# Gate grid stored in 16 KB runs, gate tiles asked for by ScalarE, gating products on GpSimd, and a first adaLN cut in two

## The chip, the core and the metric

The kernel runs on one NeuronCore of a Trainium2 chip. Its engines are TensorE (PE in the profile, its weight loads PEld), VectorE (DVE), ScalarE (ACT), GpSimd (POOL) and SyncE (SP), each with an instruction queue of its own; they meet on semaphores. Transfers are asked for by SP, ACT or POOL and carried by 16 DMA engines. The metric is the device time of one launch in microseconds, the median of the runs.

## The reference, cut to what matters

```python
def reference(x, c, ...):                       # x: 512 tokens x 1024, c: 1 x 1024, two layers
    cond = jax.nn.silu(c)
    for l in range(2):
        mod = cond @ ada_w[l] + ada_b[l]        # 1024 x 6144: "adaLN", six rows of 1024
        sh1, sc1, g1, sh2, sc2, g2 = jnp.split(mod, 6, axis=-1)
        h = modulate(x, norm_mix_g[l], sh1, sc1)
        ...                                     # l = 0: conv + RWKV mixer; l = 1: attention
        x = x + g1[:, None, :] * y
        h = modulate(x, norm_ffn_g[l], sh2, sc2)
        x = x + g2[:, None, :] * peer(h, peer_w_q[l], peer_subkeys[l], peer_u[l], peer_v[l])
    return rms_norm(x, final_g)

def peer(h, w_q, subkeys, u_tab, v_tab):        # 8 heads, 16 experts of 16384 for each
    ...                                         # e: 128 expert numbers a token, gate: softmax of their scores
    act = jax.nn.gelu(jnp.einsum('thkd,td->thk', u_tab[e], hb), approximate=False) * gate
    return jnp.einsum('thk,thkd->td', act, v_tab[e])
```

All is float32. The first mixer needs only sh1 and sc1 of `mod` at its start; g1, sh2, sc2 and g2 are first read at its end and later.

## The kernel before

The whole trunk is one program of blocks written out by hand, one after the other, with a barrier between them. Every engine runs its own code in order, and a `wait_ge` holds all that stands behind it on that engine.

**Start.** `setup` asks for c, the first weights of `ada_w[0]` and the bias row, which it spreads over 128 partitions into `core.mod`. `first_adaln` multiplies `cond` with 12 chunks of 512 columns (2 MB each) in a ring of two (`weight_stream`), and DVE adds each product to `core.mod` (L326). Then come the norm, and `even_in`: PE multiplies the input projection, 23 groups of 16 matmuls (L287), ACT evacuates it (L473), and DVE computes the causal convolution (L487 to L494) once the first two chunks are there and their sigmoid is done. POOL only clears a pad (L481). The next block (`conv_and_decays`) starts when all five engines are through.

**PEER layer** (`peer_mix`, once for each of the two layers). Tokens of blocks 0 and 1 are GATHERED: for each of the 256 slots (128 a block), POOL fetches one row of 8 KB (u and v halves) for each of the 128 tokens by an indirect DMA (L1933), DVE takes the dot product with the u half (L1972), ACT makes the weight (L2095, L2098), and DVE adds the weighted v half (L1961). Slots go in pairs: 128 pairs. There are 8 buffers for slots, and a buffer is free after L1961 (`uv_free`). Tokens of blocks 2 and 3 are DENSE: their gates are laid out as a grid of 16384 experts by 256 tokens (`gate_grid` in HBM), built by PE from one-hot rows in 64 groups (L2199), evacuated by ACT into two staging tiles (L2088), and stored by SP in 8 chunks of 32 tokens (L1867), each 2 MB in runs of 128 B. Then a loop over 128 expert tiles follows, n = 0 to 127: PE makes the hidden products of tile n+14 (L2211), ACT its gelu (L2113), DVE multiplies tile n by its gates (L2027, 128x256), and PE multiplies the result with the v rows of the tile (L2239). Tile weights come by SP: u 512 KB (L1862) and v 512 KB (L1899) a tile, gates 512 KB for four tiles (L1894) in runs of 1 KB, all in one queue.

**What sets the order in the loop.** DVE takes, for each n: gating of n, dots of pair n+2, values of pair n+1; and after pairs 8, 24, 40, ... 104 also `choose`, the selection of the next 32 slots (some 18 us in L1624 to L1710). ACT takes, for each n: gelu of tile n+14, weights of pair n+2. PE takes hidden n+14, then tile n, which waits for `gated`. Before the loop, DVE ends with `choose(0)` and POOL waits for it to fetch the first slot; SP waits until the last chunk of the grid has landed (`stored`) and then asks for the first gate tiles.

```python
            for n in range(E_TILES):                                     # DVE, L2024 on
                dve.wait_ge(g_read, n + 1)
                dve.wait_ge(gate_loaded[n // GATE_GROUP % 2], 16 * (n // GATE_GROUP // 2 + 1))
                dve.tensor_tensor(w_tile(n), w_tile(n), gate_tiles[...][:, n % GATE_GROUP, :], ALU.mult).then_inc(gated, 1)
                for p in plan[n]:
                    pair(p)
                    due(p)
```

Of the kernel before, what the change touches and what calls it, by code (L numbers as in the profile page):

```python
# [28 lines left out]
P = 128  # L29
# [26 lines left out]
FAR = -1e30  # L56


class Core:


    def __init__(self, nc, stack, A):
# [12 lines left out]
        self.cond = self.sb("cond", [P, KD, P])  # L75
        self.rows = self.sb("c_rows", [P, 1, P])
# [41 lines left out]
def setup(core, stream):  # L118
# [4 lines left out]
    core.bias_loaded = core.sem("bias_loaded")  # L123
    with nc.Block() as block:
        @block.sync
        def _(sp):
            sp.dma_start(core.rows[0:KD, 0, :], A["c"].rearrange("a (k p) -> (a k) p", p=P)).then_inc(c_loaded, 16)
            stream.start(sp)
            sp.dma_start(core.mod[:, :, :].rearrange("p a b -> p (a b)"), row(A["ada_b"][0]))\
              .then_inc(core.bias_loaded, 16)  # L130
            sp.wait_ge(c_loaded, 16)

        @block.gpsimd
        def _(pool):
# [5 lines left out]
            pool.wait_ge(ident_steps, 2)  # L140

# [160 lines left out]
def first_adaln(core, stream):  # L302
# [4 lines left out]
    column = core.small[:, 0:KD]  # L307
# [150 lines left out]
def even_in(core, stream, par, tap):  # L458
# [7 lines left out]
    sig, padded = core.sem("conv_sig"), core.sem("conv_padded")  # L466

# [621 lines left out]
def rwkv_output(core, par, stream):  # L1089
# [8 lines left out]
    var_ready, root, normed, turned = (core.sem("o_" + n) for n in ("var_ready", "root", "normed", "turned"))  # L1098

    with nc.Block() as block:  # L1100
        block.sync(stream.start)

# [45 lines left out]
def even_mixer(core, w_in, own, columns, par, tap):  # L1148
# [3 lines left out]
    even_in(core, w_in, par, tap)  # L1152
# [595 lines left out]
def peer_mix(core, l, w_q, keysT, late, u_ring):  # L1748
# [31 lines left out]
    gate_tiles = [core.mod[:, V_RING, :].rearrange("p (n t) -> p n t", n=GATE_GROUP),  # L1780
                  core.cond[:, :, :].rearrange("p a b -> p (a b)").rearrange("p (n t) -> p n t", n=GATE_GROUP)]
# [30 lines left out]
    CHUNK_GROUPS = BLOCK_BUILDS // QUARTERS  # L1812

# [41 lines left out]
    with nc.Block() as block:  # L1855
        @block.sync
        def _(sp):
# [452 lines left out]
```

## Time and profile before

| | us |
|---|---|
| median of 3 runs | 3913.49 |
| lowest, highest | 3911.65, 3916.99 |
| profiled execution, own time | 3924.61 |
| its span | 3922.8 |
| busy PE, DVE, POOL, ACT | 3212.6, 2545.4, 1146.7, 659.1 |

The profile is of one execution, 11 us above the median; sums are made against its own time. A busy share is an average over stages with different limits, so the profile is read by stage: a table of windows first, then the waits in one window, then single instructions in order of time. In a line of the timeline the first number is the start, the second the duration, and the bracket tells how long the engine stood idle before it and what ended that.

### The profile page before, as it was taken

To read this page: it belongs to the slowest core of one execution; us is meant where nothing else is said; L and a number is where in the kernel's file an instruction comes from. 1 tells how busy PE (TensorE), PEld (TensorE's weight loads), DVE (VectorE), ACT (ScalarE), POOL (GpSimd) and SP (SyncE) were. 2 spreads that over 40 slices of the span, in tenths; PEclk is the share of its full clock that TensorE was granted. 3 is DMA by queue.
4 is the path that set the end of the run, shared out by engine and by line. 5 is a ranking of instruction groups with operands and counts; after the bars stand their busy time and mean duration, and the time that the engine had idled before them with its cause. 6 is when DMAs were issued, how large, how long until landed. Compare 5 with 4: busy or idle time off the path is not lost. (4 is left out here: it accounts for less than half of the span.)

```text
span 3922.8 us, 42416 instructions
## 1 busy us (share of the span) xinstructions
PE 3212.6 (82%) x14355; PEld 2101.7 (54%) x14355; DVE 2545.4 (65%) x4818; ACT 659.1 (17%) x1706; POOL 1146.7 (29%) x893
## 2 busy tenths in 40 slices
PE   8899777986588887888877977788488888988885
PEld 3343673876355555555533455577355555555552
DVE  0186762796678767867872055487586677678676
ACT  0103000144111111111111132124211111111111
POOL 0001000093334343434430000047243333433342
PEclk9899898998789999999988998899789999999997
DMA  7316012069999999999992101218999999999996
GB/s 272 125 39 238 27 45 106 4 97 120 379 383 379 372 410 377 374 408 374 381 386 102 64 2 43 109 22 130 203 381 413 368 381 372 414 374 376 399 370 262
DMA packets 497996, 988.85 MB, mean 252 GB/s; under 512 B 281756, under 2 KB 316246, under 8 KB 432014
## 3 DMA queue, kind: packets, MB, share of 16 engines
q1 hardware_dynamic: 424046, 449.57, 35.9%
q0 software_dynamic: 73760, 536.91, 33.3%
q8 instruction: 100, 1.64, 0.2%
q14 instruction: 90, 0.74, 0.1%
HBM read 950.72 MB, written 35.68 MB: 251 GB/s over the span
## 5 line engine op out<-in xcount | busy, mean ns | idle before, releaser
L1933 POOL DMA_INDIRECT pages<-in_uv,pages x512 | 828.3, 1618 | 1330.1 <-DVEq L1963 1197.2
L2211 PE MATMUL banks<-h_chan,u_ring 128*128 128x256 f32 x4096 | 991.8, 398 | 195.2 <-DMA u_ring<-in_uT 145.9
L2211 PEld LDWEIGHTS banks<-h_chan,u_ring 128*128 128x128 f32 x4096 | 816.0, 201 | 431.3 <-DMA u_ring<-in_uT 193.9
L1961 DVE SCALAR_TENSOR_TENSOR gain_row<-pages,gain_row 128x1024 f32<-128x1024 f32 x508 | 652.6, 1285 | 269.9 <-ACTq L2100 223.5
L1972 DVE CUSTOM_DVE_ANT_0 pages<-pages,h_tok 128x1024 f32<-128x1024 f32 x512 | 609.1, 1221 | 83.2 <-DMA pages<-in_uv,pages 82.9
L2239 PE MATMUL banks<-mod_rows,h_tok 128*128 128x512 f32 x1024 | 497.0, 632 | 170.3 <-DVE h_tok L2027 170.3
L2239 PE MATMUL banks<-mod_rows,h_chan 128*128 128x512 f32 x1024 | 477.0, 611 | 32.3 <-DVE h_chan L2027 19.8
L2239 PEld LDWEIGHTS banks<-mod_rows,h_tok 128*128 128x128 f32 x1024 | 206.9, 205 | 394.2 <-issue 389.1
L1921 POOL TENSOR_SCALAR mod_rows<-c_rows,mod_rows 128x128 f32<-128x128 f32 x320 | 285.0, 908 | 287.4 <-ACTq L2080 213.1
L2239 PEld LDWEIGHTS banks<-mod_rows,h_chan 128*128 128x128 f32 x1024 | 200.1, 197 | 243.1 <-issue 221.6
L273 PE MATMUL banks<-pages,h_chan 128*128 128x512 f32 x640 | 280.2, 601 | 13.1 <-DVEq L239 11.2
L2163 PE MATMUL banks<-h_chan,pages 128*128 128x256 f32 x1024 | 231.8, 387 | 2.0 <-ACTq L2047 2.0
L2199 PE MATMUL banks<-mod_rows 128*128 128x128 f32 x1024 | 147.7, 306 | 88.3 <-POOL mod_rows L1921 54.9
L273 PEld LDWEIGHTS banks<-pages,h_chan 128*128 128x128 f32 x640 | 123.4, 193 | 168.1 <-issue 165.9
L2163 PEld LDWEIGHTS banks<-h_chan,pages 128*128 128x128 f32 x1024 | 197.4, 195 | 28.9 <-issue 2.7
L2113 ACT ACTIVATE h_chan<-banks 128x256 f32<-128x256 f32 x128 | 49.0, 383 | 902.7 <-PE banks L2211 902.5
L2199 PEld LDWEIGHTS banks<-mod_rows 128*128 128x128 f32 x1024 | 141.1, 219 | 98.8 <-issue 84.8
L287 PE MATMUL banks<-h_chan,pages 128*128 128x512 f32 (+1 forms) x368 | 161.0, 601 | 1.3 <-ACTq L239 1.3
L1851 DVE TENSOR_TENSOR mod_rows<-c_rows,mod_rows 128x1024 f32<-128x1024 f32 x88 | 108.0, 1227 | 74.8 <-PE banks L2199 47.9
L2113 ACT ACTIVATE h_tok<-banks 128x256 f32<-128x256 f32 x128 | 49.0, 383 | 598.0 <-PE banks L2211 597.9
L2088 ACT COPY pages<-banks 128x512 f32<-128x512 f32 x128 | 127.2, 1059 | 125.2 <-PE banks L2199 124.8
L2098 ACT ACTIVATE pages<-pages 128x1 f32<-128x1 f32 x512 | 123.1, 287 | 19.2 <-issue 0.4
(276 smaller groups left out, 2653.4 us busy)
## 6 DMA issues: line engine op xcount, KB each, us to landing
u_ring<-in_uT SPq DMA_DIRECT2D x256, 512.0 KB, 14.8
mod_rows<-in_uv SPq DMA_DIRECT2D x256, 512.0 KB, 17.6
pages<-in_ada_w SPq DMA_DIRECT2D x24, 2048.0 KB, 8.1
gate_grid<-pages SPq DMA_DIRECT2D x16, 2048.0 KB, 13.8
pages<-in_peer_w_q SPq DMA_DIRECT2D x8, 2048.0 KB, 14.8
mod_rows<-gate_grid SPq DMA_DIRECT2D x32, 512.0 KB, 22.3
cond<-gate_grid SPq DMA_DIRECT2D x32, 512.0 KB, 18.2
pages<-in_diff_w_qkv SPq DMA_DIRECT2D x6, 2048.0 KB, 8.0
```

What stands on the lines that cost most here:

```text
L273: last = pe.matmul(core.psum[:, TB * s + b, 0:width], lhs[:, k, b * P:(b + 1) * P], wring[:, s, k, 0:width], start=(k == 0), stop=(k == KD ...
L287: last = pe.matmul(core.psum[0:m, TB * s + j, :], wring[:, s, k, j * P:j * P + m], rhs[:, k, :], start=(k == 0), stop=(k == KD - 1))
L1921: last = pool.tensor_scalar(hot_second[:, t % HOT_RING, :], columns, by_slot[:, 1, t:t + 1], None, ALU.is_equal)
L1933: pool.indirect_dma_start(uv[s], None, uv_tab, bass.IndirectOffsetOnAxis(ap=experts[:, slot:slot + 1], axis=0))\
L1961: dve.scalar_tensor_tensor(acc[:, :], v_row, weight[:, slot:slot + 1], acc[:, :], ALU.mult, ALU.add)
L1972: dve.tensor_tensor_reduce(out=row_u, in0=row_u, in1=core.h[:, GATHERED[slot // SLOTS], :], scale=1.0, scalar=0.0, op0=ALU.mult, op1=ALU.a ...
L2088: act.copy(stage[chunk % 2][:, :, at:at + BUILD].rearrange("p i t -> p t i"), core.psum[:, g % 2, :].rearrange("p (t i) -> p t i", t=BUILD ...
L2098: act.activation(weight[:, slot:slot + 1], dots[:, slot:slot + 1], ACT.Copy, scale=gates[:, slot:slot + 1])
L2163: last = pe.matmul(core.psum[:, 2 + j % Q_BANKS, 0:SPLIT], w_q.chunks[:, c, d, j * P:(j + 1) * P], core.hT[:, d, tokens], start=(d == 0), ...
L2199: last = pe.matmul(core.psum[:, g % 2, i * P:(i + 1) * P], hot_second[:, s, :], hot_first[:, s, :], start=True, stop=True)
L2211: last = pe.matmul(core.psum[:, 4 + i % G_RING, 0:DT], u_tiles[:, i % U_RING, d, :], core.hT[:, d, SPLIT:S], start=(d == 0), stop=(d == KD ...
L2239: last = pe.matmul(core.psum[:, 2 * b + half, :], w_tile(n)[:, b * P:(b + 1) * P], v_tiles[:, n % V_RING, half * COLS:(half + 1) * COLS], ...
```

## The change

1. `setup` and `first_adaln` handle only the first 2048 of the 6144 columns of adaLN (4 chunks instead of 12; the spread bias row is 1 MB instead of 3 MB). The other rows of `core.mod` are cleared by POOL, and their bias goes into partition 0 alone.
2. In `even_in` the other 4096 columns are taken in 16 pieces of 256 (1 MB each, runs of 1 KB, all asked for by POOL): pieces 0 to 7 by DVE ahead of the convolution, 8 products-and-adds each, pieces 8 to 15 by POOL, one product of 2048 elements a partition and four adds each. Both leave sums over k that still stand spread over the partitions.
3. In `rwkv_output` PE adds these over the partitions with a matrix of ones (8 matmuls), and ACT copies the sums back into `core.mod`.
4. The gate grid in HBM becomes (chunk, partition, tile, 32 tokens): a store is 16 KB in one run for each partition, a load of four tiles has runs of 512 B.
5. The first two gate loads are asked for by SP, all others by ACT, between its other steps.
6. The gating product moves from DVE to POOL, four tiles ahead in the loop: after the first 8 fetches POOL gates tiles 0 to 3, then for each n gates tile n+4 and fetches two slots.

```diff
@@ setup / trunk
-            sp.dma_start(core.mod[:, :, :].rearrange("p a b -> p (a b)"), row(A["ada_b"][0]))\
+            sp.dma_start(core.mod[:, 0:2, :].rearrange("p a b -> p (a b)"), row(A["ada_b"][0][0:EARLY_COLS]))\
               .then_inc(core.bias_loaded, 16)
+            sp.wait_ge(zeroed, 1)
+            sp.dma_start(core.mod[0:1, 2:6, :].rearrange("p a b -> p (a b)"), A["ada_b"][0][EARLY_COLS:].unsqueeze(0))\
+              .then_inc(core.bias_first, 16)
...
-        core.gate_grid = nc.dram_tensor("gate_grid", (EXPERTS, DT), F32, kind="Internal").ap()
-        ada0 = Stream(core, "ada0", A["ada_w"][0])
+        core.gate_grid = nc.dram_tensor("gate_grid", (DT // CHUNK, P, KEYS, CHUNK), F32, kind="Internal").ap()
+        ada0 = Stream(core, "ada0", A["ada_w"][0][:, 0:EARLY_COLS])
@@ even_in: GpSimd
             pool.memset(u[:, :, 0:PAD], 0.0).then_inc(padded, 1)
...
+            load_piece(0)
+            load_piece(1)
+            load_piece(PIECES // 2)
+            pool.wait_ge(core.bias_first, 16)
+            for n in range(PIECES // 2):
+                if n + 2 < PIECES // 2:
+                    pool.wait_ge(piece_used, n + 1)
+                    load_piece(n + 2)
+                pool.wait_ge(piece_loaded[2], 16 * (n + 1))
+                pool.tensor_tensor(own_piece, own_piece, over(core.cond_column, [P, KD, PIECE], 2), ALU.mult)
...
+                if m + 1 < PIECES:
+                    load_piece(m + 1)
@@ even_in: VectorE
+            for n in range(PIECES // 2):
+                dve.wait_ge(piece_loaded[n % 2], 16 * (n // 2 + 1))
+                part = partial[:, n * PIECE:(n + 1) * PIECE]
+                for k in range(KD):
+                    dve.scalar_tensor_tensor(part, pieces[:, n % 2, k, :], core.cond_column[:, k:k + 1], part,
+                                             ALU.mult, ALU.add)
+                    last = dve.drain()
+                last.then_inc(piece_used, 1)
             dve.wait_ge(sig, 1)
@@ rwkv_output
+            for n in range(sums):
+                if n >= 4:
+                    pe.wait_ge(sum_read, n - 3)
+                pe.matmul(core.psum[:, 4 + n % 4, :], ones, partial[:, n, :], start=True, stop=True).then_inc(summed, 1)
             pe.wait_ge(normed, 1)
@@ peer_mix
+    def load_gates(engine, group):
+        engine.dma_start(gate_tiles[group % 2].rearrange("p (c n) -> p c n", c=DT // CHUNK),
+                         grid[:, :, group * GATE_GROUP:(group + 1) * GATE_GROUP, :].rearrange("c p i t -> p c (i t)"))\
+              .then_inc(gate_loaded[group % 2], 16)
...
-                sp.dma_start(grid.rearrange("(n p) t -> p n t", p=P)[:, :, n * CHUNK:(n + 1) * CHUNK],
-                             stage[n % 2]).then_inc(stored[n % 2], 16)
+                sp.dma_start(grid[n], stage[n % 2]).then_inc(stored[n % 2], 16)
@@ peer_mix: GpSimd
+            for slot in range(UV_SLOTS):
+                fetch(slot)
+            for n in range(GATE_GROUP):
+                gate(pool, n)
+            for n in range(E_TILES):
+                if n + GATE_GROUP < E_TILES:
+                    gate(pool, n + GATE_GROUP)
+                for slot in range(UV_SLOTS + n * PAIR, UV_SLOTS + (n + 1) * PAIR):
+                    if slot < len(GATHERED) * SLOTS:
+                        fetch(slot)
@@ peer_mix: VectorE
-                dve.wait_ge(g_read, n + 1)
-                dve.wait_ge(gate_loaded[n // GATE_GROUP % 2], 16 * (n // GATE_GROUP // 2 + 1))
-                dve.tensor_tensor(w_tile(n), w_tile(n), gate_tiles[n // GATE_GROUP % 2][:, n % GATE_GROUP, :], ALU.mult)\
-                   .then_inc(gated, 1)
@@ peer_mix: ScalarE
+                if n % GATE_GROUP == 0 and n + 2 * GATE_GROUP < E_TILES:
+                    act.wait_ge(gated, n + GATE_GROUP)
+                    load_gates(act, n // GATE_GROUP + 2)
```

GpSimd's queue in `even_in`, before (the pad is all it has there; `own_piece` below is its own buffer, `h_tok` holds DVE's two pieces):

```order
L481 MEMSET pages 128x4x30
L208 UNCONDITIONAL_BRANCH
```

and now, to the end of the first of eight rounds and the start of the second:

```order
L497 MEMSET pages 128x4x30
L502 DMA h_tok<-in_ada_w 128x8x256 x2
L502 DMA own_piece<-in_ada_w 128x8x256
L502 DMA h_tok<-in_ada_w 128x8x256 [waits piece_used,bias_first]
L513 ISA
L513 TENSOR_TENSOR own_piece<-own_piece,small 128x2048 [waits piece_loaded2]
L516 TENSOR_TENSOR own_piece<-own_piece 128x1024
L516 TENSOR_TENSOR own_piece<-own_piece 128x512
L516 TENSOR_TENSOR own_piece<-own_piece 128x256
L521 TENSOR_TENSOR mod_rows<-mod_rows,own_piece 128x256
L502 DMA own_piece<-in_ada_w 128x8x256
L502 DMA h_tok<-in_ada_w 128x8x256 [waits piece_used]
```

DVE's pieces are asked for from inside GpSimd's rounds: the last one (the eighth) stands at the head of the sixth round, behind five rounds of products.

GpSimd's queue at the start of the dense loop, before (`experts` rows into `pages`, all 256 slots in one go):

```order
L1921 TENSOR_SCALAR mod_rows<-c_rows,mod_rows 128x128 x160
L1933 DMA pages<-in_uv,pages 128x2048 x256
```

and now:

```order
L1998 TENSOR_SCALAR mod_rows<-c_rows,mod_rows 128x128 x160
L2011 DMA pages<-in_uv,pages 128x2048 x8
L1895 TENSOR_TENSOR h_tok<-h_tok,mod_rows 128x256 x4
L1895 TENSOR_TENSOR h_tok<-h_tok,cond 128x256
L2011 DMA pages<-in_uv,pages 128x2048 x2
L1895 TENSOR_TENSOR h_tok<-h_tok,cond 128x256
L2011 DMA pages<-in_uv,pages 128x2048 x2
```

A gating product stands ahead of every two fetches. Tile n+4 is gated once the slots of pair n-1 are free, where DVE gated it only after the dots of pair n+5.

## Rows read from the trace of the kernel before

**Rows 1.** Windows by stage: start:end, length, busy us (instructions), granted clock, DMA share, GB/s.

```profile
132.00:296.00 164.00, 161.20 (x369) 69.88 (x370) 86.38 (x125) 15.31 (x26) 0.56 (x4) 0.98 0.13 46
...
990.00:2072.00 1082.00, 896.70 (x2848) 566.72 (x2848) 789.11 (x1364) 141.28 (x521) 415.33 (x256) 0.91 0.95 381
...
2813.00:3897.00 1084.00, 902.30 (x2848) 571.22 (x2848) 788.75 (x1361) 141.09 (x521) 412.92 (x256) 0.91 0.95 381
```

**Rows 2.** Windows, same columns: a full one, and two inside layer 0's second `choose`.

```profile
1000.00:1010.00 10.00, 5.75 (x16) 4.44 (x16) 3.50 (x5) 0.68 (x3) 0.54 (x1) 0.76 1.01 419
1214.00:1219.00 5.00, 0.00 (x0) 0.00 (x0) 3.88 (x9) 0.39 (x2) 0.00 (x0) 0.75 1.01 401
1219.00:1227.00 8.00, 6.55 (x16) 3.65 (x17) 7.24 (x12) 2.19 (x5) 2.40 (x2) 0.73 0.08 27
```

**Rows 3.** Timeline of PE at the first two `choose` of layer 0's loop.

```profile
1084.87 6.31 PE L2239 MATMUL banks<-mod_rows,h_tok 128*128 128x512 f32 x8 [15.72 <-DVE h_tok L2027]
...
1220.45 5.09 PE L2239 MATMUL banks<-mod_rows,h_tok 128*128 128x512 f32 x8 [8.90 <-DVE h_tok L2027]
```

**Rows 4.** Waits of PE, 1000:2072, then 2813:3897: total us, times, longest.

```profile
PE banks L2239 <- DVE h_tok L2027: 84.1, 11, 15.7
PE banks L2211 <- DMA u_ring<-in_uT: 75.0, 29, 7.8
...
PE banks L2239 <- DVE h_tok L2027: 86.2, 11, 18.0
```

**Rows 5.** Timeline of DVE: the ends of chunks 4 and 12 of adaLN.

```profile
46.84 0.69 DVE L326 TENSOR_TENSOR mod_rows<-banks,mod_rows 128x512 f32 x1 [6.18 <-PE banks L296]
...
110.81 0.69 DVE L326 TENSOR_TENSOR mod_rows<-banks,mod_rows 128x512 f32 x1 [6.29 <-PE banks L296]
```

**Rows 6.** Timeline of `even_in` on PE and DVE, and PE's first row after it.

```profile
132.50 160.96 PE L287 MATMUL banks<-h_chan,pages 128*128 128x512 f32 x368 [1.31 <-ACTq L239]
...
195.85 2.29 DVE L487 TENSOR_TENSOR pages<-pages 128x2048 f32<-128x2048 f32 x1 [64.14 <-ACT pages L476]
...
206.26 78.70 DVE L494 SCALAR_TENSOR_TENSOR pages<-pages,even_cols 128x512 f32<-128x512 f32 x112 [0.48 <-issue]
...
295.77 3.70 PE L737 MATMUL banks<-pages 128*128 128x512 f32 x8 [2.30 <-POOLq L605]
```

**Rows 7.** GpSimd's only products of two operands (line L621): ns min/median/max.

```profile
L621 POOL TENSOR_TENSOR later_row<-later_row,later_bias x12: 1249/1254/1799, 320.1 to 408.6; 1x512 f32<-1x512 f32 x12
```

**Rows 8.** Timeline around one of them: GpSimd, and DVE ahead of it and beside it.

```profile
319.19 0.69 DVE L502 TENSOR_TENSOR h_tok<-pages 128x511 f32<-128x511 f32 x1
...
320.09 1.80 POOL L621 TENSOR_TENSOR later_row<-later_row,later_bias 1x512 f32<-1x512 f32 x1 [22.61 <-ACT later_row L634]
...
320.69 1.75 DVE L502 TENSOR_TENSOR h_tok<-pages 32x511 f32<-32x511 f32 x1
```

**Rows 9.** Transfers (page, part 6): what, queue, times, KB each, median us to landing.

```profile
pages<-in_ada_w SPq DMA_DIRECT2D x24, 2048.0 KB, 8.1
gate_grid<-pages SPq DMA_DIRECT2D x16, 2048.0 KB, 13.8
...
mod_rows<-gate_grid SPq DMA_DIRECT2D x32, 512.0 KB, 22.3
...
pages<-in_hyb_w_in SPq DMA_DIRECT2D x1, 1152.0 KB, 5.4
```

**Rows 10.** Timeline of SP at the last store of the grid in layer 0.

```profile
976.34 0.36 SPq L1867 DMA_DIRECT2D gate_grid<-pages  x1
990.66 0.36 SPq L1894 DMA_DIRECT2D mod_rows<-gate_grid  x1
```

**Rows 11.** Timeline of GpSimd: its first fetch in layer 0, and one in the loop.

```profile
990.68 1.17 POOL L1933 DMA_INDIRECT pages<-in_uv,pages  x1 [25.44 <-DVEq L1701]
...
1035.78 1.92 POOL L1933 DMA_INDIRECT pages<-in_uv,pages  x1 [2.16 <-DVEq L1963]
```

**Rows 12.** Timeline of PE: the last tiles of layer 0's loop.

```profile
2063.09 8.75 PE L2239 MATMUL banks<-mod_rows,h_chan 128*128 128x512 f32 x16 [3.81 <-DVE h_chan L2027]
```

More of the change, by code:

```diff
@@ L56 @@
 FAR = -1e30
+EARLY_COLS = 2 * D
+PIECE = 256
 class Core:
@@ L466, in even_in @@
     sig, padded = core.sem("conv_sig"), core.sem("conv_padded")
+    ada_w = core.A["ada_w"][0][:, EARLY_COLS:].rearrange("(k p) n -> p k n", p=P)
+    pieces = core.h[:, :, :].rearrange("p a (b n) -> p (a b) n", n=PIECE).rearrange("p (s k) n -> p s k n", s=2)
+    partial = core.mod[:, 2:6, :].rearrange("p a b -> p (a b)")
+    piece_loaded, piece_used = [core.sem(f"piece_loaded{s}") for s in range(3)], core.sem("piece_used")
+    PIECES = 4 * D // PIECE
+    own_piece = piece_room[:, :].rearrange("p (k n) -> p k n", k=KD)
     def evacuate(act, c, s, width):
@@ L481, in _, with load_piece @@
             pool.memset(u[:, :, 0:PAD], 0.0).then_inc(padded, 1)
+            def load_piece(n):
+                slot = 2 if n >= PIECES // 2 else n % 2
+                buffer = own_piece if slot == 2 else pieces[:, slot, :, :]
+                pool.dma_start(buffer, ada_w[:, :, n * PIECE:(n + 1) * PIECE]).then_inc(piece_loaded[slot], 16)
+            load_piece(0)
[8 more added lines that the diff above has]
+                pool.tensor_tensor(own_piece, own_piece, over(core.cond_column, [P, KD, PIECE], 2), ALU.mult)
+                pool.drain()
+                for half in (KD // 2, KD // 4, KD // 8):
+                    pool.tensor_tensor(own_piece[:, 0:half, :], own_piece[:, 0:half, :], own_piece[:, half:2 * half, :],
+                                       ALU.add)
+                    pool.drain()
+                m = PIECES // 2 + n
+                part = partial[:, m * PIECE:(m + 1) * PIECE]
+                pool.tensor_tensor(part, part, own_piece[:, 0, :], ALU.add)
+                pool.drain()
+                if m + 1 < PIECES:
+                    load_piece(m + 1)
         @block.vector
         def _(dve):
+            dve.wait_ge(core.bias_first, 16)
+            for n in range(PIECES // 2):
[6 more added lines that the diff above has]
+                last.then_inc(piece_used, 1)
             dve.wait_ge(sig, 1)
@@ L1097, in rwkv_output, with _ @@
     g, bonus = core.tiles(Y_G), core.tiles(Y_BONUS)
-    var_ready, root, normed, turned = (core.sem("o_" + n) for n in ("var_ready", "root", "normed", "turned"))
+    var_ready, root, normed, turned, ones_set, summed, sum_read = (
+        core.sem("o_" + n) for n in ("var_ready", "root", "normed", "turned", "ones_set", "summed", "sum_read"))
+    ones = core.page(T_V)[:, 0:P]
+    partial = core.mod[:, 2:6, :].rearrange("p a (b n) -> p (a b) n", n=COLS)
+    sums = 4 * D // COLS
     with nc.Block() as block:
         block.sync(stream.start)
+        @block.gpsimd
+        def _(pool):
+            pool.memset(ones, 1.0)
+            pool.drain().then_inc(ones_set, 1)
         @block.vector
@@ L1151, in even_mixer @@
     columns.finish()
-    even_in(core, w_in, par, tap)
+    with core.nc.sbuf_tensor("own_piece", [P, KD * PIECE], F32) as piece_room:
+        even_in(core, w_in, par, tap, piece_room)
     f = Factors(core, own)
@@ L1888, in _ @@
                 sp.wait_ge(s, 16 * (DT // CHUNK // 2))
+            for group in range(2):
+                load_gates(sp, group)
             for n in range(E_TILES):
-                if n % GATE_GROUP == 0:
-                    group = n // GATE_GROUP
-                    if group >= 2:
-                        sp.wait_ge(gated, (group - 1) * GATE_GROUP)
-                    sp.dma_start(gate_tiles[group % 2],
-                                 grid[n * P:(n + GATE_GROUP) * P, :].rearrange("(n p) t -> p n t", p=P))\
-                      .then_inc(gate_loaded[group % 2], 16)
                 if n >= V_RING:
@@ L1923, in _, with fetch @@
                 last.then_inc(hot_b, 1)
-            for slot in range(len(GATHERED) * SLOTS):
+            def fetch(slot):
                 s = slot % UV_SLOTS
```

23 lines of the change are left out of this document (18 added, 5 removed).

## The prediction, made before the changed kernel ran

> **What bounds the kernel now.** I read the table of windows by stage first. The two dense loops take 1082 and 1084 of 3922.8 us, and in both the DMA engines are busy for 0.95 of the time at 381 GB/s, while PE works 897, DVE 789 and POOL 415 us [rows 1]. One step of such a loop moves u and v tiles (512 KB each), a quarter of a gate load (128 KB) and two gathered slots (2 MB): 3.28 MB. At the 419 GB/s of a full window [rows 2] that is 7.8 us; a step takes 1082/128 = 8.45 us. The loop is bound by transfers, so a faster engine gains only where transfers pause. They pause at one place: in layer 0's second `choose` the share is 1.01 for the first 5 us and 0.08 in the 8 us after [rows 2]. I then ask who stands still. PE stands 15.7 us at the first `choose`, 8.9 at the second, both times for L2027, the gating product behind `choose` in DVE's queue [rows 3]; over a loop this wait costs 84.1 us in 11 places in layer 0, 86.2 in layer 1 [rows 4]. Without PE no v buffer comes free, without DVE's L1961 no slot, so both kinds of transfer stop. PE's 29 waits for u tiles (75.0 us) are the DMA bound itself.
>
> The start and `even_in` bound otherwise: adaLN goes by chunks (2 MB of weights, some 8 us each) until 111.5 us [rows 5]; `even_in` is PE's 161 us without a gap, while DVE stands 64.1 us ahead of its convolution and is done at 206.26 + 78.70 = 284.96, PE at 293.5 [rows 6].
>
> **Part 1, adaLN.** *Removed:* eight chunks, 110.81 - 46.84 = 64.0 us [rows 5], and some 2 us of a bias row that is spread with 1 MB for 3 in the same queue: -66. POOL's clearing runs under the loads; SP's wait for it holds only a short row that nobody needs before `even_in`: 0.
>
> *Added in `even_in`.* The block had no DMA to speak of (0.13, 46 GB/s [rows 1]), so 16 MB there are hidden. Who computes is not: DVE's pieces are asked for from POOL's queue, and the eighth stands behind five rounds of POOL. A round is products and adds of 2048 + 1024 + 512 + 256 + 256 = 4096 elements. POOL's nearest rows take 1.254 us for 512 [rows 7]: 8 x 1.25 = 10.0 us. Its own next piece comes only after the last add: 1 MB, from the 1152 KB of [rows 9] in 5.4 us, say 5, and 1 us for issue: 16 us. By the clock of before the first round ends at about 153, four more at 217, the eighth piece lands at 224, and DVE's eight operations on 256 columns (3.4 us), one of them held behind a POOL product of 2048 elements (5 us), end near 232. The convolution starts there and not at 195.85, and takes 89.1 us. POOL's last rounds lie beside it, and here rows warn: a DVE product that takes 0.69 us alone takes 1.75 when a POOL product runs beside it [rows 8]. Two rounds' products of 10 us then hold DVE for 20: 232 + 89 + 20 = 341, while the block ended by PE near 295.5 [rows 6]. Cost +46. Bounds: with 13 us a round (loads in 3) and no holding +8; 16 us and no holding +21 to 23; 20 us (products half as fast again) and holding +66. I take +46, since [rows 8] is a row of this kernel and shows the holding.
>
> The rule behind this is in the Trainium skill, "SBUF — State Buffer", section "SBUF: two separate sides": the port pair shared by DVE and GpSimd is an exclusive lock for a whole instruction, against a DVE operation with two SBUF inputs too. By that rule, with which the 1.75 for 0.69 us agrees, the term is the +46 above; without it it would be +22. It speaks against this change.
>
> *Moved to the end of the mixer:* eight matmuls of PE and eight copies of ACT. Four matmuls wait for copies, which stand behind the square root; some 0.7 us each (as the adds of 512 columns in [rows 5]): +4, bounds 0 to 6. PE stands still near 45 us at the end of `even_in` and restarts at a lower clock: the stretches of [rows 2] show 0.73 to 0.76 after pauses against 0.98 in `even_in` [rows 1]; 16 us of work at that ratio cost some 4: +4, bounds 0 to 6.
>
> Sum: -66 + 46 + 8 = **-12** (bounds -50 to +10).
>
> **Part 2, the dense loops, for each layer.** *Store.* The last chunk of the grid is issued at 976.34, and SP asks for gates at 990.66, 14.3 us later [rows 10]; POOL's first fetch, 990.68, waits for DVE's choice [rows 11], so it doesn't move. Stores of 2 MB take 13.8 us in 128-byte runs, weights of the same size in 2 KB runs 8.1 [rows 9]. With 16 KB runs SP gets free 6 us earlier and v and gates start under the choice: -6 (bounds 0 to -9). In the build itself ACT waits for PE and not for the store: nothing.
>
> *Gates no longer behind `choose`.* Gating moves to POOL, which stands four tiles ahead, so PE goes on through a `choose` with tiles whose transfers run meanwhile. The waits of PE at the seven `choose` are 15.7, 8.9, 9.1, 9.1, 8.7, 8.8 and 8.8 us, in sum 69 of the 84.1 (the first two in [rows 3], the sum in [rows 4]). At 897/128 = 7 us of PE a tile [rows 1] this is 10 tiles, and each frees 1 MB of u and v: 2.5 us at 419 GB/s. So 25 us of pauses get filled. The pauses total 7 x 7.5 = 52 us, which is the upper bound; the lower is 0, if PE meets its limit at once: its hidden tiles come through ACT, whose gelu of tile n+14 stands behind the weights of pair n+2, which need DVE's dots. The gathers, two thirds of the bytes, stop in `choose` as before, therefore I take **-25**.
>
> *Tail:* the last tile waited 3.81 us for DVE and ran 8.75 [rows 12]; gates ready ahead: -4 (bounds 0 to -8).
>
> *Added:* gate loads of 512 KB now in runs of 512 B. The two sizes of run in [rows 9] differ by 13.8 - 8.1 = 5.7 us for 15360 more runs, 0.37 ns a run; a layer has 16384 more: +6 (bounds 0 to +12). The Trainium skill, "DMA: Bandwidth & Descriptors", section Specifications, has full line rate from runs of 512 B on; by it this would be 0; no row here has a run of 512 B.
>
> *At nothing:* DVE loses 128 products; it works 789 of 1082 us and isn't the bound. POOL gains 128 products of 256 elements, 0.6 us each by [rows 7] and up to 1.8 when held by DVE, beside two fetches of 1.9 [rows 11]: at most 5.6 in 8.3 us. POOL's queue puts fetches behind `gate(n+4)`; as PE's hidden tiles are 14 ahead, its operand is there unless a gate load is late. A gate load has three steps (25 us) until POOL stands, and four gathers in flight cover 16 us more; it lands in 22.3 now [rows 9]. ACT pays an issue each four steps of its 141 us in 1082 [rows 1].
>
> Sum a layer: -6 - 25 - 4 + 6 = **-29**, both layers **-58**.
>
> **Total** -12 - 58 = -70: of the profiled 3924.6 us, 3854.6 are left. The median stood 11.1 under the profiled time: **3843**.
>
> **Rivals.**
> (A) *The pauses vanish wholly and nothing holds DVE.* With `choose` the only work between dots, DVE is relieved and catches up: -6 - 52 - 8 + 0 = -66 a layer, part 1 -66 + 21 + 8 = -37. Total -169: **3744**. For it: DVE has 290 us of slack a loop [rows 1]. Against: [rows 8].
> (B) *PE is already at its lead when `choose` comes.* PE then stops a tile later, for u or for ACT. -4 a layer, part 1 -12: -20, **3893**. For it: u waits of 75 us show that PE isn't far behind its transfers [rows 4].
> (C) *Slower: POOL stands for a gate load with the fetches behind it.* Place: `gate(n+4)` for each fourth n. 512-byte runs, beside 8 KB rows in another queue, get a smaller share; the point is 25 + 16 = 41 us from issue to landing, against 22.3 now. Beyond, each group of four pays the excess: at 43 us 30 groups pay 2 us, +60 a layer. -70 + 120 = +50: **3963**. Against: it needs nearly twice the landing time.
> (D) *The store isn't faster in 16 KB runs*, because HBM or 16 engines set its 13.8 us. The change then doesn't do there what it says: +12, 3855, inside the forecast's range.
>
> **How the numbers follow.** Forecast with its own spread (3800 to 3885; D in it) 0.52; A 0.18; B 0.16; C, with other delays of POOL, 0.14. A measurement of this kernel tells about 0.2% (8 us) from no change. Faster: the forecast, A, nearly all of B, less the far end where the part 1 bound and no gain in the loop meet: 0.80; same 0.04; slower 0.16. The range takes in A's 3744 and B's 3893, each with a little beyond it, 3740 to 3905, and leaves out C and the far sides of A and B.
>
> **What would show it.** Last product of adaLN near 46 us; the first convolution row of DVE near 165 (232 less 66) and PE's idle after `even_in` near 45 us, with DVE rows longer beside POOL's. The 2 MB store in 8 us and not 14. In a `choose`: PE at work for a further 9 us or so, DMA share there well above 0.08, and no wait of PE for POOL's gating beyond 2 us; the 84 us row near 15. Gate loads in 20 to 30 us. Wrong would be: POOL idle for gates in the loop (C); PE's wait of some 8 us kept but named ACT or DMA (B); a loop of 1020 us (A); or a convolution that starts by 150.

## The result and the profile after

| | us |
|---|---|
| median after, 4 runs (lowest, highest) | 3847.12 (3844.68, 3859.21) |
| median before, 4 runs beside them | 3915.24 |
| ratio, 95% interval | 0.9831 (0.9806 to 0.9855) |
| profiled execution after, own time and span | 3848.61, 3846.8 |
| profiled execution before, own time and span | 3924.61, 3922.8 |

The change makes the kernel 1.7% faster. The forecast was 3843 (-70 by the profiled execution); the profiles stand 76.0 us apart, the medians 68.1. First the start and `even_in`, from DVE's and PE's timeline:

```profile
41.76 0.69 DVE L335 TENSOR_TENSOR mod_rows<-banks,mod_rows 128x512 f32 x1 [6.18 <-PE banks L305]
...
164.01 8.49 DVE L533 SCALAR_TENSOR_TENSOR mod_rows<-h_tok,small,mod_rows 128x256 f32<-128x256 f32 x8 [7.35 <-DMA h_tok<-in_ada_w]
172.68 2.29 DVE L539 TENSOR_TENSOR pages<-pages 128x2048 f32<-128x2048 f32 x1 [0.19 <-issue]
...
177.04 98.72 DVE L546 SCALAR_TENSOR_TENSOR pages<-pages,even_cols 128x512 f32<-128x512 f32 x120
```

```profile
64.58 160.77 PE L296 MATMUL banks<-h_chan,pages 128*128 128x512 f32 x368 [1.32 <-ACTq L248]
276.33 6.09 PE L789 MATMUL banks<-pages 128*128 128x512 f32 x8 [50.98 <-POOLq L657]
```

The last adaLN product stands at 41.76 where it stood at 110.81 [rows 5]: -69.1. From there to the next block's first matmul it was 295.77 - 110.81 = 185.0 us [rows 5, 6], now 276.33 - 41.76 = 234.6: +49.6. The convolution starts at 172.68 and takes 103 us (89 before), and PE stands 51.0 us at the block's end. One round of GpSimd:

```profile
145.29 3.60 POOL L513 TENSOR_TENSOR own_piece<-own_piece,small 128x2048 f32<-128x2048 f32 x1 [4.20 <-DMA own_piece<-in_ada_w]
149.21 4.62 POOL L516 TENSOR_TENSOR own_piece<-own_piece 128x1024 f32<-128x1024 f32 x3 [0.32 <-issue]
153.98 0.72 POOL L521 TENSOR_TENSOR mod_rows<-mod_rows,own_piece 128x256 f32<-128x256 f32 x1
...
156.19 0.88 POOL L502 DMA_DIRECT2D h_tok<-in_ada_w  x1
```

8.9 us of products, 4.2 us of waiting for its own piece, and only behind both the request for DVE's. From this block to the first PEER layer the program takes 2.8 us longer than before (662.12 - 276.33 against 678.78 - 295.77). So part 1 gave -69.1 + 49.6 + 2.8 = -16.7 us.

The dense loops, from the first fetch to the last value: 1063.6 and 1061.6 us, where they took 1088.8 and 1091.5. Their windows (columns as in [rows 1]), and the waits of layer 0's loop (total us, times, longest):

```profile
971.00:2036.00 1065.00, 872.16 (x2848) 553.45 (x2848) 781.83 (x1241) 152.54 (x521) 489.75 (x384) 0.92 0.97 388
2767.00:3829.00 1062.00, 871.60 (x2848) 553.82 (x2848) 780.80 (x1240) 152.37 (x520) 486.70 (x384) 0.92 0.97 387
```

```profile
DVE pages L2061 <- DMA pages<-in_uv,pages: 220.2, 128, 8.1
PE banks L2299 <- ACT h_tok L2198: 115.2, 7, 17.8
POOL h_chan L1895 <- DMA cond<-gate_grid: 50.4, 8, 7.0
POOL h_chan L1895 <- DMA mod_rows<-gate_grid: 46.1, 8, 6.8
POOL h_tok L1895 <- DMA cond<-gate_grid: 41.6, 7, 7.4
PE banks L2327 <- POOL h_chan L1895: 18.3, 6, 9.3
```

The 84.1 us of PE for DVE's gating [rows 4] are gone, but in their place stands a longer wait: 115.2 us in seven places, the seven `choose`, for ACT's gelu (L2198). ACT's queue shows why: behind each `choose` it makes the exponentials of the chosen scores (L2158), and it waits for them 17.8 us with its gelus behind.

```profile
1337.17 0.23 ACT L2158 ACTIVATE pages<-pages 128x32 f32<-128x32 f32 x1 [17.82 <-DVEq L1771]
...
1338.71 0.38 ACT L2198 ACTIVATE h_tok<-banks 128x256 f32<-128x256 f32 x1
...
1341.58 0.37 ACTq L1885 DMA_DIRECT2D mod_rows<-gate_grid  x1
```

The third `choose` of layer 0 is the yardstick for all kernels below. DVE takes up its dots again at 1356.6 before and at 1338.3 now; the two windows of each kernel are the 16 us that end some 2 us before this moment, and the 10 us around it in which transfers pause. Before, then after:

```profile
1338.70:1354.70 16.00, 9.04 (x34) 6.12 (x33) 14.23 (x59) 2.24 (x5) 0.94 (x1) 0.95 1.02 408
1354.70:1364.70 10.00, 7.86 (x22) 4.81 (x23) 8.79 (x17) 2.58 (x6) 3.36 (x2) 0.74 0.18 48
```

```profile
1320.30:1336.30 16.00, 1.77 (x5) 0.47 (x3) 14.57 (x61) 0.00 (x0) 2.19 (x3) 0.67 1.02 412
1336.30:1346.30 10.00, 7.06 (x21) 5.20 (x22) 8.65 (x17) 3.17 (x8) 3.61 (x3) 0.68 0.49 152
```

PE works 1.8 of the 16 us where it worked 9.0, and yet the transfers' share in the 10 us is 0.49 where it was 0.18: the pause shrank from 8.2 to 5.1 us. With the same window at every `choose`, the seven pauses of layers 0 and 1 sum to 51.6 and 51.4 us before and to 33.4 and 34.8 now: 18 and 17 of the 25 and 30 us by which the loops are shorter. One pause lost 2.5 us on average, the third somewhat more. Shorter windows within it, before and then after:

```profile
1356.60:1360.70 4.10, 3.86 (x6) 1.86 (x7) 3.86 (x7) 1.12 (x5) 0.01 (x1) 0.60 0.00 0
```

```profile
1341.60:1344.90 3.30, 3.30 (x13) 2.61 (x12) 3.02 (x5) 0.38 (x1) 2.23 (x2) 0.83 0.55 157
```

Before, nothing moves until GpSimd asks for the next slot, at 1360.69. Now the first transfer of the pause is the gate load that ACT asks for at 1341.58: 157 GB/s for 3.3 us are just its 512 KB, and 0.55 of 3.3 us are 1.8 of the 3.1 us. The other 1.3 us lie at the pause's start: the transfers ended some 1.6 us ahead of DVE's dots before (a share of 0.39 in the 2.6 us ahead of them) and end 0.2 us ahead of them now (0.65 in the last 1.3 us, 0.07 in the next 3.3). The gating product that stood right ahead of the dots (0.4 us) is part of that; about 1 us stays open.

Ahead of the loop and at its end (timelines of SP and of DVE, then the row of DVE before that answers to it):

```profile
957.63 0.32 SPq L1950 DMA_DIRECT2D gate_grid<-pages  x1
964.01 0.37 SPq L1885 DMA_DIRECT2D mod_rows<-gate_grid  x1
```

```profile
2027.60 1.23 DVE L2124 TENSOR_TENSOR banks<-banks,mod_rows 128x1024 f32<-128x1024 f32 x1
```

```profile
2071.87 1.23 DVE L2039 TENSOR_TENSOR banks<-banks,mod_rows 128x1024 f32<-128x1024 f32 x1 [8.60 <-PE banks L2239]
```

SP asks for gates 6.4 us after the last store (14.3 before, [rows 10]), and DVE's wait of 8.6 us for PE's last tile is gone.

```profile
gate_grid<-pages SPq DMA_DIRECT2D x16, 2048.0 KB, 6.3
mod_rows<-gate_grid ACTq DMA_DIRECT2D x30, 512.0 KB, 30.6
cond<-gate_grid ACTq DMA_DIRECT2D x30, 512.0 KB, 34.3
```

In the transfers (as [rows 9]) a store lands in 6.3 us for 13.8, a gate load in 30.6 to 34.3 for 18.2 to 22.3.

### The profile page after: what moved, and what is told of

The parts are those of the page before. It is cut to its first block and busy times, and to the rows that moved or that the text cites. A ratio compares the mean times of both kernels' runs of the same rounds, so it can differ in the third digit from the quotient of the medians.

```text
span 3846.8 us, 42298 instructions
## 1 busy us (share of the span) xinstructions
PE 3109.2 (81%) x14243; PEld 2050.6 (53%) x14243; DVE 2582.6 (67%) x4618; ACT 686.5 (18%) x1714; POOL 1381.5 (36%) x1207
## 3 DMA queue, kind: packets, MB, share of 16 engines
q0 software_dynamic: 78112, 553.68, 35.4%
q10 hardware_dynamic: 62400, 31.46, 2.8%
## 5 line engine op out<-in xcount | busy, mean ns | idle before, releaser
L2299 PE MATMUL banks<-h_chan,u_ring 128*128 128x256 f32 x4096 | 972.4, 392 | 308.8 <-ACT h_tok L2198 234.3
L2299 PEld LDWEIGHTS banks<-h_chan,u_ring 128*128 128x128 f32 x4096 | 798.7, 197 | 544.5 <-issue 352.2
L2011 POOL DMA_INDIRECT pages<-in_uv,pages x512 | 730.8, 1427 | 868.4 <-DVEq L2052 730.5
L2061 DVE CUSTOM_DVE_ANT_0 pages<-pages,h_tok 128x1024 f32<-128x1024 f32 x512 | 637.5, 1255 | 468.8 <-DMA pages<-in_uv,pages 439.8
L2050 DVE SCALAR_TENSOR_TENSOR gain_row<-pages,gain_row 128x1024 f32<-128x1024 f32 x508 | 680.3, 1339 | 61.8 <-issue 1.9
L2327 PE MATMUL banks<-mod_rows,h_tok 128*128 128x512 f32 x1024 | 466.3, 599 | 20.5 <-POOL h_tok L1895 20.5
L2180 ACT ACTIVATE pages<-pages 128x2 f32<-128x2 f32 x256 | 52.1, 203 | 1473.1 <-DVEq L2063 1473.1
L2327 PEld LDWEIGHTS banks<-mod_rows,h_tok 128*128 128x128 f32 x1024 | 195.9, 192 | 222.9 <-issue 217.0
L1934 DVE TENSOR_TENSOR mod_rows<-c_rows,mod_rows 128x1024 f32<-128x1024 f32 x88 | 108.0, 1227 | 69.1 <-PE banks L2287 44.3
L296 PEld LDWEIGHTS banks<-h_chan,pages 128*128 128x128 f32 (+1 forms) x368 | 69.4, 189 | 92.2 <-issue 90.4
## 6 DMA issues: line engine op xcount, KB each, us to landing
mod_rows<-gate_grid ACTq DMA_DIRECT2D x30, 512.0 KB, 30.6
cond<-gate_grid ACTq DMA_DIRECT2D x30, 512.0 KB, 34.3
```

The costliest lines, as they stand in the source:

```text
L296: last = pe.matmul(core.psum[0:m, TB * s + j, :], wring[:, s, k, j * P:j * P + m], rhs[:, k, :], start=(k == 0), stop=(k == KD - 1))
L2011: pool.indirect_dma_start(uv[s], None, uv_tab, bass.IndirectOffsetOnAxis(ap=experts[:, slot:slot + 1], axis=0))\
L2050: dve.scalar_tensor_tensor(acc[:, :], v_row, weight[:, slot:slot + 1], acc[:, :], ALU.mult, ALU.add)
L2061: dve.tensor_tensor_reduce(out=row_u, in0=row_u, in1=core.h[:, GATHERED[slot // SLOTS], :], scale=1.0, scalar=0.0, op0=ALU.mult, op1=ALU.a ...
L2299: last = pe.matmul(core.psum[:, 4 + i % G_RING, 0:DT], u_tiles[:, i % U_RING, d, :], core.hT[:, d, SPLIT:S], start=(d == 0), stop=(d == KD ...
L2327: last = pe.matmul(core.psum[:, 2 * b + half, :], w_tile(n)[:, b * P:(b + 1) * P], v_tiles[:, n % V_RING, half * COLS:(half + 1) * COLS], ...
```

## The experiments

All start from the changed kernel but `e8_dense_only`; each was timed beside the kernel before.

| run | median us | ratio to before | third pause, us | seven pauses, layers 0 and 1, us |
|---|---|---|---|---|
| the kernel before | 3915.2 | 1 | 8.2 | 51.6, 51.4 |
| the change | 3847.1 | 0.9831 | 5.1 | 33.4, 34.8 |
| e1_vector_all | 3813.5 | 0.9738 | | 35.9, 33.9 |
| e2_requests_first | 3833.2 | 0.9784 | | 36.2, 35.0 |
| e3_gating_vector | 3965.2 | 1.0124 | 8.3 | 59.2, 59.9 |
| e4_gates_sync | 3890.9 | 0.9931 | 7.5 | 53.5, 55.0 |
| e5_grid_128B | 3855.5 | 0.9839 | 6.3 | 35.4, 36.6 |
| e6_gelu_ahead | 3817.4 | 0.9742 | 2.8 | 12.6, 9.9 |
| e8_dense_only | 3868.0 | 0.9868 | | 35.2, 35.1 |
| e9_lead_one | 3852.2 | 0.9835 | 4.3 | 30.3, 30.2 |
| e10_sync_early | 3810.2 | 0.9714 | 3.1 | 20.9, 16.4 |
| e11_vector_act | 3874.7 | 0.9890 | 6.0 | 41.9, 42.7 |
| c1_vector_and_gelu | 3780.4 | 0.9645 | 2.0 | 10.7, 12.1 |
| c2_all_three | 3854.2 | 0.9847 | 4.2 | 28.7, 29.9 |

A pause is 10 us times one less the transfers' share, in the 10 us around the moment in which DVE takes up its dots behind a `choose`. The intervals of the ratios are 0.0013 to 0.0025 to either side, so a difference of under some 10 us between the change and a run isn't clear of noise.

### Who adds the adaLN pieces: e1_vector_all, e2_requests_first

```diff
 e1: GpSimd only asks, DVE adds all 16 pieces from three buffers
-            for n in range(PIECES // 2):
...
+            for n in range(3, PIECES):
+                pool.wait_ge(piece_used, n - 2)
+                load_piece(n)
 e2: all requests for DVE's pieces stand ahead of the first round
+            for n in range(PIECES // 2 - 2):
+                pool.wait_ge(piece_used, n + 1)
+                load_piece(n + 2)
```

> The changed kernel with all 16 adaLN pieces of even_in added up by DVE (three buffers), GpSimd only asks for them. Theory 1 (the convolution starts late because DVE's pieces are asked for from inside GpSimd's rounds, and GpSimd's products hold DVE during the convolution): DVE needs 3.5 us a piece, 16 x 3.5 = 56 us from 72.4, so the convolution starts near 129 instead of 172.7, takes 89 and not 103 us, ends near 218, under PE's end at 225.4. The next block starts near 228 instead of 276.3: -48, a time near 3799. Rival (the transfers of the pieces set the pace, 5.1 us each as the changed kernel's own pieces took from request to first product): 82 us, convolution from 154 to 243, -31, a time near 3816.

> The changed kernel with all requests for DVE's eight pieces ahead of GpSimd's first round; the eight rounds of GpSimd stay as they are. The theory that GpSimd's two-operand operations hold DVE's: DVE's pieces end near 105, the convolution starts with the sigmoid near 128, but then some six rounds of 9 to 10 us lie beside it instead of two, it takes 89 + 6 x 9 = 143 us and ends near 271, 5 us ahead of now: a time near 3842. Rival (only the place of the requests in GpSimd's queue matters, holding costs no more than the 14 us seen now): convolution 128 to 231, a time near 3803.

DVE's convolution in e1, then in e2:

```profile
146.56 2.29 DVE L524 TENSOR_TENSOR pages<-pages 128x2048 f32<-128x2048 f32 x1 [0.19 <-issue]
...
150.93 84.31 DVE L531 SCALAR_TENSOR_TENSOR pages<-pages,even_cols 128x512 f32<-128x512 f32 x120
```

```profile
126.20 4.48 DVE L539 TENSOR_TENSOR pages<-pages 128x2048 f32<-128x2048 f32 x1 [7.25 <-ACT pages L492]
...
134.35 127.76 DVE L546 SCALAR_TENSOR_TENSOR pages<-pages,even_cols 128x512 f32<-128x512 f32 x120
```

e1 gained 34 us, not 48: a piece takes DVE 4.5 us and not 3.5, so the convolution starts at 146.6, not at 129; it then takes 88.7 us, and the next block starts at 235.8. The time lies 14 us above the theory's 3799 and close to the rival's 3816, but the rival's cause (transfers of 5.1 us a piece) is not there: DVE waited for a piece only twice after the first, 1.2 and 1.0 us. In e2 the convolution starts as soon as the sigmoid is there, at 126.2, but some seven rounds of GpSimd lie beside it, and it takes 135.9 us instead of 88.7: 47 us for seven rounds of 9.9 us of products. So 46 us of earlier start gave 14 us in the end. The rival, by which the place of the requests is all, fell (3803 expected, 3833 measured); the theory was 9 us too dear: seven rounds at 7 us, and not six at 9. In e2's first lines a DVE product of 2048 elements takes 4.48 us where it takes 2.29 alone.

### Who gates, and who asks for gates: e3, e4, e10, e11, e9

```diff
 e4: gate loads back in SP's queue, at the old place
-  (ACT)        act.wait_ge(gated, n + GATE_GROUP); load_gates(act, n // GATE_GROUP + 2)
+  (SP)  if n % GATE_GROUP == 0 and n >= 2 * GATE_GROUP:
+            sp.wait_ge(gated, n - GATE_GROUP); load_gates(sp, n // GATE_GROUP)
 e3: as e4, and DVE gates tile n at its old place; GpSimd no longer gates
 e10: as e4, but one group earlier
+  (SP)  if n % GATE_GROUP == 0 and n >= GATE_GROUP and n + GATE_GROUP < E_TILES:
+            sp.wait_ge(gated, n); load_gates(sp, n // GATE_GROUP + 1)
 e11: DVE gates as in e3; ACT asks, for group n // 4 + 1
 e9: GpSimd gates tile n+1 instead of n+4 ahead of its two fetches
```

> The changed kernel with the gating product back on DVE at its old place, behind choose, and the later gate loads back in SP's queue; grid in 16 KB runs and the adaLN split stay. Theory (the loops gained by gating out of DVE's queue): the transfers' pause in each choose goes back from 4.3 to 7.3 us, and the start of the loop waits for DVE again: +20 to +25 us a layer, a time near 3892. Rival (the stores in 16 KB runs carry the gain of the loops): at most +10 in all, near 3857.

> The changed kernel with only the later gate loads back in SP's queue; GpSimd gates as in the change. Theory (which engine asks matters only in that ACT's request falls into the pause at the end of a choose, 0.5 MB = 1.3 us each): seven pauses of 5.5 in place of 4.3 us, +8 a layer at most, a time of 3847 to 3863. Rival A (who asks is of no account): 3847 within 5. Rival B (in SP's queue a gate load stands behind loads that wait for PE, so it lands late and GpSimd stands for it with its fetches): over 3870.

> The changed kernel with the later gate loads asked for by SP, but one group of four tiles earlier than in the run before of that kind (which took 44 us more than the change). Theory 'time of the request': GpSimd stood 316 us for gates there because SP reaches the request only when PE has used tile 4g-4; asked for four tiles earlier it lands in time, and the time is that of the change, 3847 within 8. Rival 'shared queue': 1024 runs of 512 B between the v and u loads of the same queue hold those back whenever they are asked for: near 3880 to 3900.

> The changed kernel with the gating product on DVE at its old place and the gate loads asked for by ACT (one group later than in the change, or ACT and DVE would wait for each other). With gates from SP this took 3965. Theory (DVE's gating waits for a late gate load, with all dots behind it, and ACT's request removes most of that; what stays is gating behind choose with pauses of 7 to 8 us, +22 a layer): 3885 to 3905. Rival (gating on DVE is itself the cost): above 3940. Rival (GpSimd's part gives nothing): 3847 to 3860.

> The changed kernel with GpSimd gating one tile ahead instead of four. Theory (a lead lets PE run ahead so that its v and u loads are asked for early; what counts for the pauses is that and not only that gating left DVE's queue): PE stops earlier in a choose, pauses near 5.5 to 7 us again, +10 to +20 a layer, a time of 3865 to 3885. Rival (leaving DVE's queue is all): 3847 within 6.

The windows of the yardstick in e4, in e11 and in e10, and e10's waits:

```profile
1331.70:1347.70 16.00, 4.52 (x14) 2.13 (x12) 14.57 (x61) 0.00 (x0) 2.28 (x3) 0.79 1.02 404
1347.70:1357.70 10.00, 6.86 (x20) 5.24 (x21) 8.67 (x16) 2.99 (x8) 3.41 (x3) 0.65 0.25 84
```

```profile
1314.70:1330.70 16.00, 0.00 (x0) 0.00 (x0) 14.26 (x59) 0.00 (x0) 0.94 (x1) 0.58 1.02 415
1330.70:1340.70 10.00, 7.91 (x17) 4.27 (x18) 8.73 (x17) 2.58 (x6) 3.36 (x2) 0.64 0.40 118
```

```profile
1311.00:1327.00 16.00, 11.65 (x37) 6.96 (x37) 14.57 (x61) 2.24 (x5) 2.24 (x3) 0.94 1.02 405
1327.00:1337.00 10.00, 10.00 (x29) 6.80 (x29) 8.65 (x17) 3.06 (x8) 3.47 (x3) 0.76 0.69 246
```

```profile
PE banks L2299 <- DMA u_ring<-in_uT: 126.4, 23, 11.7
...
POOL h_chan L1895 <- DMA cond<-gate_grid: 80.9, 7, 12.3
POOL h_chan L1895 <- DMA mod_rows<-gate_grid: 71.0, 7, 11.2
POOL h_tok L1895 <- DMA cond<-gate_grid: 70.5, 7, 10.7
```

Neither the theory nor rival A of e4 held, but rival B did (over 3870): the gate loads in SP's queue cost 44 us, and GpSimd stood 316 us for them in layer 0's loop. e3 cost 118 where 45 was expected. So who asks, or when, is worth more than who gates. With ACT asking, gating on DVE (e11) is 28 us slower than the change, 14 a layer, less than its theory had and more than its rival; e11 also asks for each gate load a group later than the change, and the 14 us hold that too. With SP asking late, it is 74 slower (e3 against e4). e10 tells queue from time: in SP's queue but one group of tiles earlier, the time fell to 3810, 81 under e4 and 37 under the change. The shared queue is thus not what cost e4 its 44 us; the time of the request is. But the mechanism that was written with it fell too: GpSimd still stands 222 us for gates in e10's loop, so the loads do not land in time. What differs is PE. In the change it is as far ahead as ACT lets it when a `choose` begins, and stops (1.8 of 16 us); in e10 it waits 126 us for u tiles during the loop, still has room then, and works through the `choose` (11.7 of 16 us, then 10 of 10). Whether SP's wait for `gated` or the gate loads' 512-byte runs ahead of the u tiles hold PE back there was not tried apart.

e9: with a lead of one tile instead of four the time is 3852, inside the rival's 6 us. Within the noise, leaving DVE's queue counts and the lead doesn't.

### The grid, the gelus, the two parts apart: e5, e6, e8

```diff
 e5: the grid is (EXPERTS, DT) again: stores in 128 B, gate loads in 1 KB runs
 e6: ACT, ahead of exps(k) of each choose
                     weigh(p)
+                    if p % CHOICE_PAIRS == CHOICE_PAIRS // 2 and p // CHOICE_PAIRS + 1 < len(GATHERED) * QUARTERS:
+                        for i in range(3):
+                            hidden(gelus)
+                            gelus += 1
                     due(p)
 e8: the kernel before with the dense part alone
```

> The changed kernel with the old layout of the gate grid (stores in runs of 128 B, loads of four tiles in runs of 1 KB); all else stays. By the prediction's terms the slow last store costs 6 us a layer before the loop's loads can start and the longer runs of the loads give 6 back: 3847 within 5. Rival (the store matters more, since SP's v loads and gate loads now set when GpSimd can gate its first four tiles): +8 or more a layer, 3863 or above.

> The changed kernel, but ACT makes the gelus of three more hidden tiles ahead of the exponentials that wait for a choose. Theory (in a choose PE stands 13 to 18 us for ACT, whose gelu is behind the exponentials, and so no v and u tile is asked for): PE goes on for three tiles, 3 MB = 7.5 us of transfers in a pause of 4.3: the pauses go, up to 7 x 4 = 28 us a layer, a time near 3797. Rival A (PE meets the next limit, a tile later, as GpSimd's gates are only four ahead of its stopped fetches): one tile, 2.5 us a pause, -17 a layer, near 3813. Rival B (the transfers made in the pause are missing after it, since buffers limit what is under way): same time, 3847.

> The kernel before with only the dense part of the change (grid layout, gate loads by ACT, gating on GpSimd); adaLN stays whole in 12 chunks. Theory (the two parts add up): the adaLN part gave 16.7 us up to the start of the first PEER layer in the two profiles, so 3847 + 17 = 3864. Rival (they do not add up, since the loops shift with what stands ahead): off by more than 8.

e5 is 8.4 us slower than the change by the medians and 3 by the ratios, which isn't clear of noise: the new layout, its stores and its shorter runs taken together, is worth 2 to 4 us a layer as measured, which can't be told from the theory's 0; the rival's 3863 lies above all four runs of e5 (highest 3856.9). The profile has one of the two parts: the gate loads of e5, the same bytes in runs of 1 KB, took 2.4% of the 16 engines' span, 92.5 us, for 107.7 in the change, so the shorter runs cost some 8 us a layer of the engines' time (6 to 10, as the shares are rounded). In the first `choose` of each layer's loop of e5, PE, which stood 0.4 to 0.9 us for each u tile there, worked on to the end of the `choose`, and the transfers don't pause at all. e8 came out at 3868.0, 20.9 above the change, where the profiles had 16.7 and the expectation was 3864: the two parts add up within 4 us. e6's windows:

```profile
1320.30:1336.30 16.00, 15.75 (x57) 10.57 (x57) 14.57 (x61) 0.16 (x1) 2.27 (x3) 1.00 1.02 412
1336.30:1346.30 10.00, 0.41 (x2) 0.01 (x1) 8.65 (x17) 2.34 (x6) 3.52 (x3) 0.65 0.72 249
```

PE works 15.8 of the 16 us, the pause falls from 5.1 to 2.8 (all fourteen: from 68 us to 23), and the kernel gains 30 us, near rival A's 34 and not the theory's 50; as A has it, PE's next limit is GpSimd, for whose products into `h_chan` it waits 85.8 us in 16 places of layer 0's loop (18.3 in 6 in the change). It shows on this kernel what the prediction had supposed of the change: PE working through a `choose` fills the pause. After it PE stands (0.4 of 10 us), so part of what it does early it does not do later.

### Two combinations: c1, c2

> The changed kernel with both of two earlier edits: all adaLN pieces of even_in on DVE, and three gelus ahead of the exponentials of a choose. They lie in different stages, so the gains should add: 3847 - 34 - 30 = 3783. Rival (the loops feed on the same slack, or shift against the clock): off by more than 10.

> The changed kernel with three edits: all adaLN pieces of even_in on DVE, gate loads asked for by SP one group earlier, and three gelus ahead of the exponentials of a choose. Theory: the first two lie in different stages and add (3847 - 34 - 37 = 3776); the third finds pauses of only some 3 us left, six a layer, and in the runs so far its extra gelus came with 5 us more of busy transfers: at most another -25, most likely -10, a time of 3750 to 3776. Rival (early requests and gelus ahead fill the same pauses and crowd each other out): 3776 or above.

c1 came out at 3780.4, 3 us from the sum; it is the fastest kernel of this study, 0.9645 of before (0.9625 to 0.9664). c2 was to be faster still and is 74 us slower than c1, above its rival's 3776 too. Its windows, its ACT, and DVE's wait:

```profile
1288.90:1304.90 16.00, 14.38 (x50) 9.18 (x49) 5.73 (x14) 1.16 (x3) 1.01 (x1) 1.00 0.89 325
```

```profile
1288.45 0.38 ACT L2186 ACTIVATE h_tok<-banks 128x256 f32<-128x256 f32 x1 [5.86 <-PE banks L2290]
1297.22 0.38 ACT L2186 ACTIVATE h_tok<-banks 128x256 f32<-128x256 f32 x1 [8.39 <-PE banks L2290]
1304.11 0.38 ACT L2186 ACTIVATE h_tok<-banks 128x256 f32<-128x256 f32 x1 [6.50 <-PE banks L2290]
...
1305.80 0.23 ACT L2146 ACTIVATE pages<-pages 128x32 f32<-128x32 f32 x1
```

```profile
DVE pages L1761 <- ACT pages L2146: 78.1, 7, 13.8
```

The three extra gelus are free only where PE's products are already there. In c2, as in e10, PE isn't ahead, each gelu waits for its product (5.9, 8.4 and 6.5 us), the exponentials stand behind them, and DVE waits in the middle of its `choose`: 78.1 us in seven places. Early requests and e1 without the extra gelus were not run together.

## Why the prediction came out, step by step

**The bound.** Right: the loops stayed bound by transfers (388 GB/s), and the gain came from their pauses.

**adaLN, -66.** Measured -69.1.

**even_in, +46.** Measured +49.6. The step was right in its mechanism and nearly in size because two of its terms were off against each other. A round was 16 to 17 us (16 foreseen), with 8.9 us of products for 10. DVE's piece alone took 4.4 us (e1) for 3.4, and the convolution started at 172.7 for 165; counted from the last adaLN product it is 131 us for 121. GpSimd's last two rounds held DVE for 14 us, not 20; e2 gives the same 7 a round. By the Trainium skill, "SBUF — State Buffer", section "SBUF: two separate sides", a DVE operation with two SBUF inputs and a GpSimd operation that reads SBUF lock each other out, the first to start for its whole length; e2 agrees in kind, with 47 of some 69 us of GpSimd's products lost to DVE.

**The mixer's end and the clock, +8.** Measured +2.8, within its bounds; its two terms were not seen apart. Part 1 came to -16.7 for -12, all behind it to -59.3 (the two loops to -25.2 and -29.9) for -58.

**Store, -6 a layer.** The request for gates came 7.9 us sooner after the last store, near the foreseen 6. What that saved in the loop is not seen apart.

**Gates no longer behind choose, -25 a layer.** Here the step failed though its number came near: "PE goes on through a `choose` with tiles whose transfers run meanwhile". PE stopped earlier than before, after 1.8 of the 16 us, since ACT's gelus stand behind the exponentials. That is close to the lower bound's reason, by which ACT's gelus stand behind work that needs DVE, and PE was at the end of its lead, as in rival B. What B drew from it, that the pauses stay, was wrong as well: they lost 2.5 us each, 18 and 17 a layer. The runs show what shortened them, in the third `choose`. Who asks: 7.5 to 5.1 us (e4 against the change); the row at 1341.58 shows ACT asking for a gate load right behind `choose`, before GpSimd or PE ask for anything, and this load fills 1.8 us. Who gates, with the place of the request: 6.0 to 5.1 us (e11). These steps don't add up to the 3.1 us from the kernel before, as e3, with both taken back, has longer pauses than that kernel; about 1 us is open. A kernel in which PE does go on, e6, has the pause at 2.8. So the total is near for a reason that was not foreseen, and that is luck.

**Tail, -4.** DVE's wait of 8.6 us for PE at the end went, the upper bound.

**512-byte runs, +6, and the requests by ACT, at nothing.** The first shows in the profile of e5 with some 8 us a layer of the engines' time, near its +6; together with the store the layout gave 2 to 4 us a layer (e5), not clear of noise, where the forecast had 0. The second failed as a term: the requests by ACT are worth 44 us (e4), about two thirds of what the whole change gained. The prediction costed them by the issue and by the landing of a load, and not by when the queue that asks gets there.

**Waits for gates.** Foreseen was no wait of PE for gating over 2 us; in layer 0's loop there were 11, 29 us in all, the longest 9.3, and GpSimd stood 138 us for gate loads, which the prediction had named as a sign of being wrong. Rival C's place was right, its point (41 us to landing) was not reached at 34.3, and no fetch was late enough to lose the gain.

Of the rivals, A (3744) would have needed pauses of nothing: even e6 keeps 1.6 us on average.

## What to carry to other kernels

Before crediting an engine with working on through a stall, follow every queue that feeds it to its head: here the gelus that PE needs stood behind a single small operation that waited for the stalled engine. Moving a request to another queue moves its time; cost it by where the asking engine stands at that moment, not by the issue. Reordering a queue is free only while its producer is ahead: the same three gelus gave 30 us in one kernel and, with the requests moved, went with a loss of 74 against c1.

## What the runs showed of the hardware

A store of 2 MB lands in 13.8 us with runs of 128 B and in 6.3 with 16 KB; a load of 2 MB of weights in runs of 2 KB lands in 8.0. The gate loads' queue moved 31.46 MB in 512-byte runs for 2.8% of the 16 engines' span, 107.7 us: 292 GB/s, where the gathers' queue, in 8 KB rows, moved 553.68 MB for 35.4%, 407 GB/s; in e5 the same gate loads in runs of 1 KB had 340 GB/s. The rows of the change:

```profile
q0 software_dynamic: 78112, 553.68, 35.4%
...
q10 hardware_dynamic: 62400, 31.46, 2.8%
```

The Trainium skill, "DMA: Bandwidth & Descriptors", section Specifications, has full line rate from 512 B on; this trace has 0.72 of the gathers' rate there. A GpSimd product of 2048 elements took 3.60 us, less than three times the 1.25 of 512 elements in [rows 7].
